# The front of a hybrid encoder: time steps projected turned, first states ahead of the gate tiles

### Which function is being tuned?

```python
proj = h @ w_in
z, xbc, dt_raw, u, gates = jnp.split(proj, SPLITS, axis=-1)
y_a = _ssd_branch(z, xbc, dt_raw, ...)      # dt = softplus(dt_raw + bias), decays by cumsum(dt * a)
y_b = _s5_branch(u, ...)                    # states of x_k = Abar x_(k-1) + Bbar u_k, both directions
g_a, g_b = jnp.split(gates, 2, axis=-1)
mix = jax.nn.sigmoid(g_a) * y_a + jax.nn.sigmoid(g_b) * y_b
h = _layer_norm(ALPHA * h + mix @ w_o, ln1_g, ln1_b)
aff = softmax(h @ w_router)                 # the router; then experts, then a second layer norm
```

### What does the change do?

The projection of the time steps leaves the ring of weight slices. Its 1024x48 weights and the router's are loaded into a spare buffer while u is projected; all ring slots are renumbered by one, so the first gate slice has its slot free after u tile 4 instead of tile 6. The time steps come out turned (48 rows of 512) behind the last u tile, and four transposes put them right. GpSimd adds the eight slices of the scaled router weights first, so their column sums take one matmul instead of eight. The first round's Toeplitz blocks and states go ahead of the first two gate tiles, which become fills of round 0, and the decay sums follow among these fills.

```diff
@@ -125,7 +125,6 @@
 def weight_slices():
 
     s = [("w_in", 0, KT, COL_U + P * U_SLICES[i], P * (U_SLICES[i + 1] - U_SLICES[i])) for i in range(3)]
-    s += [("w_in", 0, KT, COL_DT, 2 * HEADS)]
     s += [("w_in", 0, KT, c0 + 512 * n, 512) for n in range(2) for c0 in (COL_GA, COL_GB)]
...
-    FIRST_GATE = 4
+    FIRST_GATE = 3
...
-    fills_before = [EARLY + 3 * q for q in range(NQ)] + [FILLS]
-    fill_bank = lambda t: (4, 7)[(t - EARLY) % 3 % 2]
+    fills_before = [0] + [EARLY + 3 * q for q in range(1, NQ)] + [FILLS]
+    fill_bank = lambda t: (4, 7)[(t - EARLY) % 3 % 2 if t >= EARLY else t]
...
+        dt_rows = xraw0[0:2 * HEADS, 1, 2:2 + SEQ]
+        wr_sums = xraw0[:, 2, 2:2 + 7 * 2 * EXPERTS].rearrange("p (r k e) -> p r k e", r=2, k=7)
+        cum_turned = xraw0[0:TT * HEADS, 2, 2:2 + 2 * P]
+        w_dt = xraw0[:, 3, 2:2 + KT * 2 * HEADS].rearrange("p (k h) -> p k h", k=KT)
...
-                    return (s.u_ps, U_SLICES[i + 1]) if i < 3 else (s.dt_ps, 1)
+                    return s.u_ps, U_SLICES[i + 1]
...
-            slices(0, FIRST_GATE + 1)
+            slices(0, FIRST_GATE)
             sp.dma_start(w_r[:, 0], A["w_router"][0].rearrange("(k p) e -> p k e", p=P)).then_inc(s.wr_loaded, 16)
+            sp.dma_start(w_dt, A["w_in"][0].rearrange("(k p) n -> p k n", p=P)[:, :, COL_DT:COL_DT + 2 * HEADS]).then_inc(s.wr_loaded, 16)
+            slices(FIRST_GATE, FIRST_GATE + 1)
 
             sp.wait_ge(s.u_stored, 16 * (S5_W // P))
             for b in range(2):
@@ -666,9 +671,13 @@
                         [last(coarse[:, r, gs, :], FINE) for r in range(2)], s.tab_ready)
...
-            pool.wait_ge(s.wr_loaded, 16)
+            pool.wait_ge(s.wr_loaded, 32)
             n.link(pool.tensor_tensor(w_r[:, 1], w_r[:, 0], last(ln1_cols[:, 1], EXPERTS), ALU.mult))
             pool.tensor_tensor(w_r[:, 0], w_r[:, 0], last(ln1_cols[:, 0], EXPERTS), ALU.mult).then_inc(s.wr_scaled, 1)
+            pool.wait_ge(s.wr_scaled, 1)
+            n.link(pool.tensor_tensor(wr_sums[:, :, 3:7], w_r[:, :, 0:4], w_r[:, :, 4:8], ALU.add))
+            n.link(pool.tensor_tensor(wr_sums[:, :, 1:3], wr_sums[:, :, 3:5], wr_sums[:, :, 5:7], ALU.add))
+            pool.tensor_tensor(wr_sums[:, :, 0], wr_sums[:, :, 1], wr_sums[:, :, 2], ALU.add).then_inc(s.wr_scaled, 1)
 
...
-            act.wait_ge(s.dt_abs, 1)
-            f(w_end[:, :, :], w_end[:, :, :], ACT.Exp, scale=-1.0).then_inc(s.dt_exp, 1)
-            act.wait_ge(s.dt_exp, 1)
-            f(w_end[:, :, :], w_end[:, :, :], ACT.Ln, bias=ones[:, 0:1]).then_inc(s.dt_ln, 1)
-            act.wait_ge(s.broadcasts_loaded, 80)
-            f(a_neg, a_neg, ACT.Exp).then_inc(s.dt_ln, 1)
+            def time_step_exponents():
+                act.wait_ge(s.dt_abs, 1)
+                f(w_end[:, :, :], w_end[:, :, :], ACT.Exp, scale=-1.0).then_inc(s.dt_exp, 1)
+                act.wait_ge(s.broadcasts_loaded, 80)
+                f(a_neg, a_neg, ACT.Exp).then_inc(s.dt_ln, 1)
+                act.wait_ge(s.dt_exp, 1)
+                f(w_end[:, :, :], w_end[:, :, :], ACT.Ln, bias=ones[:, 0:1]).then_inc(s.dt_ln, 1)
...
+                if t == GATES + 2:
+                    act.wait_ge(s.cum_stored, 16)
                 f(xraw0[:, t - GATES, 2:2 + SEQ], ps[:, bank, :], ACT.Copy).then_inc(s.gate_copied, 1)
...
             input_blocks(0)
-            output_blocks(0)
-            gate(0, 0)
+            act.wait_ge(s.u_ps, S5_W // P + 1)
+            f(dt_rows, ps[0:2 * HEADS, 5, :], ACT.Copy).then_inc(s.u_copied, 1)
             act.wait_ge(s.rows_ps, 1)
-            n.done(f(logit_rows.rearrange("p r e -> p (r e)"), ps[:, 7, 0:2 * EXPERTS], ACT.Copy))
-            act.wait_ge(s.seg_ps, 1)
-            H = HEADS
-            seg = ps[:, 5, 0:16 * H].rearrange("p (k c h) -> p k c h", k=4, c=TT)
...
-            f(e_all, ps[:, 6, 0:8 * H].rearrange("p (c h) -> p c h", c=TT), ACT.Exp).then_inc(s.seg_exp, 1)
-            gate(1, 1)
-            act.wait_ge(s.seg_ps, 2)
-            f(y5[0:TT * H, 0:2 * P], ps[0:TT * H, 3, 0:2 * P], ACT.Copy).then_inc(s.seg_exp, 1)
-            act.wait_ge(s.seg_exp, 2)
-            act.dma_start(cum_dram.rearrange("d r q -> r d q"), y5[0:TT * H, 0:2 * P].rearrange("r (d q) -> r d q", d=2)).then_inc(s.cum_stored, 16)
+            n.done(f(logit_rows.rearrange("p r e -> p (r e)"), ps[:, 2, 0:2 * EXPERTS], ACT.Copy))
+
+            def segment_exponents():
+                H = HEADS
+                act.wait_ge(s.seg_ps, 1)
+                seg = ps[:, 5, 0:16 * H].rearrange("p (k c h) -> p k c h", k=4, c=TT)
+                f(e_cs[:, :, 0:H], seg[:, 0], ACT.Exp)
+                f(e_cs[:, :, H:2 * H], seg[:, 1], ACT.Exp)
+                f(w_end[:, :, 0:H], seg[:, 2], ACT.Exp)
+                f(w_end[:, :, H:2 * H], seg[:, 3], ACT.Exp)
+                f(e_all, ps[:, 6, 0:8 * H].rearrange("p (c h) -> p c h", c=TT), ACT.Exp)
+                f(cum.rearrange("p d c h -> p (d c h)"), ps[:, 5, 0:8 * H], ACT.Copy).then_inc(s.seg_exp, 1)
+
+            def sums_turned():
+                act.wait_ge(s.seg_ps, 2)
+                f(cum_turned, ps[0:TT * HEADS, 5, 0:2 * P], ACT.Copy).then_inc(s.seg_exp, 1)
+                act.wait_ge(s.seg_exp, 2)
+                act.dma_start(cum_dram.rearrange("d r q -> r d q"), cum_turned.rearrange("r (d q) -> r d q", d=2)).then_inc(s.cum_stored, 16)
...
-                if q == 0:
-                    act.wait_ge(s.cum_stored, 16)
-                else:
+                if q >= 1:
                     act.wait_ge(s.y5_stored, 16 * 2 * T * q)
...
+                if q == 0:
+                    output_blocks(0)
+                    time_step_exponents()
                 if 1 <= q < NQ - 1:
                     input_blocks(q + 1)
                 if q >= 1:
                     gelu(q - 1)
                 for t in range(fills_before[q], fills_before[q + 1]):
                     (gate if t < GATES else first_channels)(t, fill_bank(t))
-                    if q == 0 and t == fills_before[q] + 1:
+                    if t == 1:
+                        segment_exponents()
+                    elif t == 2:
+                        output_blocks(1)
                         input_blocks(1)
-                        output_blocks(1)
+                    elif t == 3:
+                        sums_turned()
                     elif 1 <= q < NQ - 1 and t == fills_before[q]:
...
-            w = slice_wait()
-            for c in range(TT):
-                for k in range(KT):
-                    r = mm(ps[:, 5, 48 * c:48 * c + 48], xT[:, k, P * c:P * c + P], w[:, k, 0:48], k == 0, k == KT - 1)
-            r.then_inc(s.dt_ps, 1)
+            pe.wait_ge(s.wr_loaded, 32)
+            for k in range(KT):
+                r = mm(ps[0:2 * HEADS, 5, :], w_dt[:, k, :], xT[:, k, :], k == 0, k == KT - 1)
+            r.then_inc(s.u_ps, 1)
+            pe.wait_ge(s.wr_scaled, 2)
+            mm(ps[:, 2, 0:2 * EXPERTS].rearrange("p (r e) -> p r e", r=2), ones, wr_sums[:, :, 0], True, True).then_inc(s.rows_ps, 1)
             gate_w = [None]
 
...
-            pe.wait_ge(s.u_copied, 6)
-            for t in range(2):
-                gate(t, t % 2)
-            pe.wait_ge(s.wr_scaled, 1)
-            for k in range(KT):
-                r = mm(ps[:, 7, 0:2 * EXPERTS].rearrange("p (r e) -> p r e", r=2), ones, w_r[:, :, k, :], k == 0, k == KT - 1)
-            r.then_inc(s.rows_ps, 1)
-            pe.wait_ge(s.da_ready, 1)
-            H = HEADS
-            for i, (m, c0) in enumerate(((m_le, 0), (m_ge, H), (m_gt, 0), (m_lt, H))):
-                mm(ps[:, 5, 96 * i:96 * i + 96].rearrange("p (c h) -> p c h", c=TT), m, da[:, :, c0:c0 + H], True, True)
-            mm(ps[:, 6, 0:8 * H].rearrange("p (c h) -> p c h", c=TT), ones, da, True, True).then_inc(s.seg_ps, 1)
+            def time_steps_turned():
+                pe.wait_ge(s.u_copied, S5_W // P + 1)
+                for c in range(TT):
+                    r = pe.transpose(ps[:, 7, 48 * c:48 * c + 48], dt_rows[:, P * c:P * c + P], ident[0:2 * HEADS, 0:2 * HEADS])
+                r.then_inc(s.dt_ps, 1)
+
+            def segment_sums():
+                H = HEADS
+                pe.wait_ge(s.da_ready, 1)
+                for i, (m, c0) in enumerate(((m_le, 0), (m_ge, H), (m_gt, 0), (m_lt, H))):
+                    mm(ps[:, 5, 96 * i:96 * i + 96].rearrange("p (c h) -> p c h", c=TT), m, da[:, :, c0:c0 + H], True, True)
+                mm(ps[:, 6, 0:8 * H].rearrange("p (c h) -> p c h", c=TT), ones, da, True, True).then_inc(s.seg_ps, 1)
+
+            def sums_turned():
+                pe.wait_ge(s.seg_exp, 1)
+                for d in range(2):
+                    r = pe.transpose(ps[0:TT * HEADS, 5, P * d:P * d + P], cum[:, d].rearrange("p c h -> p (c h)"), ident)
+                r.then_inc(s.seg_ps, 1)
 
...
-                if q == 0:
+                if q == 1:
                     pe.wait_ge(s.seg_exp, 2)
-                    pe.wait_ge(s.gate_copied, EARLY)
...
```

(32 more changed lines are left out.)

### What does the profiler show before the change?

One profiled execution on the slowest core, in us unless ns is written; L12 is line 12 of the kernel. 1 busy time (PEld: TensorE's weight loads), 2 busy tenths in 40 slices (PEclk: granted clock), 3 DMA queues, 4 the chain that ended last, 5 costly groups with the idle time before them and its releaser, 6 DMA issues.

```text
span 2068.4 us, 20135 instructions
## 1 busy us (share of the span) xinstructions
PE 1890.5 (91%) x8454; PEld 932.6 (45%) x8454; DVE 673.8 (33%) x1170; ACT 394.8 (19%) x708; POOL 289.7 (14%) x284
## 2 busy tenths in 40 slices
PE   8999999999999997999888989988988988988987
PEld 4656578566678753333323333333333333323332
DVE  6599869798865352001000000100100100100103
ACT  1434322289710031000000000000000000000001
POOL 1696533165300000000000000000000000000001
PEclk9899999999999998999999999999999999989999
DMA  5622313233333577999999999999999999999995
GB/s 145 140 81 72 117 55 113 76 123 122 108 145 111 217 301 293 404 428 435 431 432 431 431 432 431 432 431 431 432 430 432 431 431 432 430 431 432 431 423 239
DMA packets 78954, 638.16 MB, mean 309 GB/s; under 512 B 19932, under 2 KB 33680, under 8 KB 60816
## 3 DMA queue, kind: packets, MB, share of 16 engines
q1 hardware_dynamic: 66224, 628.99, 74.2%
q10 hardware_dynamic: 12640, 7.89, 1.3%
HBM read 626.98 MB, written 9.88 MB: 308 GB/s over the span
## 4 chain that ended last, share of the span: by engine, by line
PE 48%; DMA 39%; DVE 3%; ACT 1%; issue 1%; SPq 0%; DVEq 0%
PE ps L1134 47%; DMA arena<-in_w_e 39%; ACT arena L778 1%; DVE arena L1984 1%; ACT L778 0%; DVE arena L1981 0%; PE ps L1636 0%; PE ps L1245 0%; DVE arena L2306 0%; DVE arena L2271 0%; PE ps L1388 0%; DVE arena L2300 0%; DVE arena L2206 0%; DVE arena L2208 0%; PE ps L1524 0%
## 5 line engine op out<-in xcount | busy, mean ns | idle before, releaser
L1134 PE MATMUL ps<-arena 128*64 128x512 f32 (+9 forms) x7856 | 1814.9, 520 | 138.9 <-DMA arena<-in_w_e 122.5
L1134 PEld LDWEIGHTS ps<-arena 128*64 128x64 f32 (+2 forms) x7856 | 861.4, 159 | 1060.9 <-issue 863.9
L778 ACT ACTIVATE arena<-ps 128x512 f32<-128x512 f32 (+5 forms) x305 | 169.5, 581 | 1524.2 <-PE ps L1134 895.9
L2271 DVE TENSOR_TENSOR arena<-arena,ps 128x512 f32<-128x512 f32 (+1 forms) x48 | 30.1, 644 | 691.3 <-PE ps L1134 691.3
L770 POOL TENSOR_TENSOR arena<-arena 128x1024 f32<-128x1024 f32 x3 | 7.0, 2350 | 1348.9 <-ACT arena L778 1348.9
L2280 DVE TENSOR_TENSOR arena<-arena,ps 128x512 f32<-128x512 f32 x48 | 33.1, 690 | 402.3 <-PE ps L1134 402.3
L778 ACT ACTIVATE arena<-arena 128x128 f32<-128x128 f32 (+10 forms) x261 | 118.4, 509 | 97.6 <-DVE arena L1984 36.9
L778 ACT ACT_TABLE_LOAD x74 | 94.9, 1283 | 29.8 <-issue 24.7
L1984 DVE SCALAR_TENSOR_TENSOR arena<-arena 128x512 f32<-128x512 f32 x80 | 67.9, 849 | 2.8
L703 POOL TENSOR_TENSOR arena<-arena 128x768 f32<-128x768 f32 x16 | 28.4, 1778 | 82.8 <-DVE arena L2035 49.0
L1636 PE MATMUL ps<-arena 128*128 128x128 f32 x176 | 25.7, 295 | 7.0 <-DVE arena L2271 5.9
(11 more groups left out here) (220 smaller groups left out, 778.4 us busy)
## 6 DMA issues: line engine op xcount, KB each, us to landing
arena<-in_w_e SPq DMA_DIRECT2D x76, 5632.0 KB, 29.3
arena<-in_w_e SPq DMA_DIRECT2D x15, 2816.0 KB, 26.4
arena<-in_w_e SPq DMA_DIRECT2D x26, 1408.0 KB, 15.6
arena<-in_w_in SPq DMA_DIRECT2D x9, 2048.0 KB, 8.6
arena<-in_w_e SPq DMA_DIRECT2D x12, 1536.0 KB, 16.7
arena<-cumulative_scratch SPq DMA_DIRECT2D x16, 768.0 KB, 5.0
arena<-in_w_in SPq DMA_DIRECT2D x5, 1536.0 KB, 6.5
arena<-in_w_out_ssd SPq DMA_DIRECT2D x4, 1536.0 KB, 6.7
```

The source lines that it names most:

```text
L778: return act.activation(out, in_, func, **kw)
L1134: return pe.matmul(out, lhsT, rhs, start=a, stop=z)
L2271: tt(o, o, ps[:, 3 + i, 0:w], ALU.mult).then_inc(s.hid_ready, 1)
```

### How fast was the old version?

| what | value |
|---|---|
| time, median of 3 runs | 2069.79 us (2068.78 to 2072.78) |
| the profiled execution | 2070.14 us, its span 2068.4 us |
| TensorE busy, whole span | 1890.5 us (91%) |
| chain of waits, whole span | PE 48%, DMA 39%, DVE 3%, ACT 1% |
| first piece of the chain of waits | at 157.51 us, PE L1245 |
| granted TensorE clock, 62 to 70 us | 0.50 |
| granted TensorE clock, 92 to 96 us | 0.57 |

### What happened to the run time?

About level: a run takes 0.19% more time than it did.

The changed kernel took 2074.52 us (median of 17 runs, 2072.88 to 2078.29) against 2071.51 us (17 runs, 2068.78 to 2073.92) for the kernel before on the same chip: a ratio of 1.0019, with an interval of 1.0012 to 1.0026. The time lies inside the range and within 0.2% of the kernel before, but the difference is resolved, and it goes the other way than the changed stage does in the profiled pair.

The account below looks back on a forecast made before the run. TensorE was taken to bound the front from 57 us on. Savings on time steps, router and waits were set against a new wait for u and netted to nothing: 2069.5 us, no change, range 2064 to 2075.

Parts of the forecast that it names:

- What is won or lost before 157.5 us should reach the end whole.: From 157.5 to 319 us TensorE's matmuls are the chain of waits, and the expert weights load only after it.
- The time steps and the router: Early TensorE work: 64 records of 9.8 us become a 7.15 us tile; eight router sums become one, saving about 1.7 us.
- The new wait for u: Before the first states: u is back from memory at about 77 us, TensorE idles 10 us and its clock falls.
- The second round: Its start on TensorE: about 122 us instead of 119.50, 2.8 us late, summed from u's return, states, slow clock, gate tiles and sums.
- The wait of 2.23 us before the third round's states: At 157.51 us: falls away, since VectorE starts its recurrence some 7 us sooner.
- The net of the front: All gains and losses before 157.5 us together: nothing.

### Why the time came out within the range, and which step was wrong

**The main cause of the measured outcome.** The kernel became 0.19% (some 3 us) slower in a stage whose work the diff leaves as it was (only its weight slots are numbered anew), 300 us into the program. The change took 58 matmul records and 58 weight-load records out of TensorE's program. With that, a 16 KB packet of instructions no longer fell into the load of one xBC weight slice. The slice lands 7.7 us after its issue instead of 9.0, and GpSimd, which adds quarters of that slice for the products that follow, starts 11.75 us behind VectorE's first convolution instead of 13.1. In that place its sums hold up VectorE's convolutions by 13.3 us instead of 9.25. TensorE, which waits for VectorE, is released 3.92 us later, counted from that convolution, and idles 5.49 us instead of 1.61; its clock falls to half, which costs 2.1 us more. That makes 6.0 us, against a front that is 0 to 2.5 us sooner. Holding GpSimd's sums back by one wait took 5.6 us off the changed kernel, and had no effect on the old one that can be told from noise. Putting 126 instructions without work (waits for something long done) into TensorE's program brought the load's 9.0 us, the start at 13.07 us and the idle 1.61 us back in the changed kernel; putting 117 into the old one made them 7.7, 11.79 and 5.50 us there. That the number of TensorE's instructions moves the start of the sums, and with it the loss, is shown both ways. That the packet is what lengthens the load rests on eight traces: the load took 9.0 to 9.2 us in the three with the packet in it and 7.6 to 7.8 in the five without. No run moved the packet and left all else as it was.

**"What is won or lost before 157.5 us should reach the end whole."** This is the step that failed. It put the effect of the change on every stage behind 157.5 us at nothing, since it took all that lies between there and the expert weights for a chain of TensorE's matmuls. In the profiled pair the front had won 2.5 us at that point, and the end came 2.7 us later: the term that stood at nothing measured 6.0 us in the xBC stage, of which 0.8 were taken back before the end. The chain has places where TensorE waits for VectorE, and how long depends on when a load lands for GpSimd; one of them, 1.61 us at 352.91 us, stood in the trace before.

**The time steps and the router.** Forecast: 64 narrow records of 9.8 us become a tile of 7.15 us. The tile took 7.1 us. Eight router sums were to become one and save 1.7 us; their records went from 1.9 to 0.4 us. Both were right or nearly so.

**The new wait for u.** Forecast: u is back at about 77 us, TensorE idles 10 us, and its clock falls. Measured: u was there at 75.43 us after 9.74 us idle, and the granted clock was 0.50 from 70 to 78 us. This was right within 1.6 us: u's loads began 5.4 us sooner than before (59.23 instead of 64.66 us), where 3.7 us had been counted.

**The second round.** Forecast at 122 us (the terms add up to 122.3) instead of 119.50; it came at 119.25. The sum was oversized by some 3 us. 1.6 us of it is u's earlier return. Another 2.4 us is a cost counted twice: 2 us of slow clock were added to a time for the states (5.7 us) that had been read where most records already ran slowly (granted clock 0.57 from 92 to 96 us), and the two together, 7.7 us, measured 5.25 (75.43 to 80.68). The gate tiles and sums behind the states took 1.0 us more than forecast, which gave some of it back.

**The wait of 2.23 us before the third round's states.** Forecast to go; it went, and those states came 2.5 us sooner.

**The net of the front.** Forecast: nothing. The profiled pair says 2.5 us sooner, but the first convolution came at 298.48 and 296.94 us in two traces of kernels with the old front, and at 295.96, 297.22 and 297.80 in three with the new one: 0.7 us between the means, with a spread of 1.5 to 1.8 us. With GpSimd's sums held back alike in both kernels, the one with the new front was 0.11% faster, which is not resolved. So "nothing" may be right, and how much up to 2.5 us the front is worth stays open. The wait for u seems worth filling, though its price is not resolved either: with the sums held back and one gate tile put back ahead of the states the changed kernel became another 0.15% (3.1 us) faster, with intervals that overlap a little. The wait fell to 3.08 us, and the records behind it ran at full clock.

The predicted 2069.5 us was 5 us under the measured median. That the time still lies in the range, and the ratio so near 1, is luck: a front that came out as forecast or a little better met a loss behind it that was not in the sum at all.

### What carries over to other kernels?

A front that ends sooner is not a gain until each later place where TensorE waits for another engine has been read: find in the trace what sets the start of the engine that it waits for, and ask whether that start moves along. Where GpSimd's sums and VectorE's SBUF operations can meet, try fixing their order with a wait, rather than leave it to the landing of a load: here one wait was worth 5.6 us in the changed kernel, and nothing that can be told in the old one, where the load landed later. And when two builds differ in a stage that the diff doesn't touch, compare the DMA queues there, the instruction queue among them.

### What did the runs show of the hardware?

A load took longer wherever a packet of instructions lay among its packets. A 2 MB load took 9.0 to 9.2 us in the three traces in which a 16 KB packet lay among its packets, and 7.6 to 7.8 in the five without. The Trainium skill, "Runtime: NRT & Kernel Launch", section "Instruction fetch mechanics", says that an engine's instructions are refilled in blocks of 16 KiB by its own DMA queue, and that the cost is mostly hidden. The size agrees with the 1.10 MB in 67 packets of the kernel before. Whether TensorE waited for the packet no run here shows; from the load beside it the packet was not hidden.

GpSimd's sums seem to hold VectorE operation by operation, each for about the length of one sum: four convolutions beside sums of 2.65 us and their like take 8.68 us. If one of the four ran free in 0.78 us (3.12 / 4), that leaves 2.63 us for each of the other three; this is an estimate, since the view merges the four. Operations with an operand in PSUM stay at 0.68 beside the same sums. The Trainium skill, "SBUF — State Buffer", section "SBUF: two separate sides", states that the port pair which the two engines share is locked for a whole instruction, against a VectorE operation with two SBUF inputs. The trace agrees: 8.68 us for 3.12 with two SBUF inputs, and no change at 0.68 with one of them in PSUM. A TENSOR_SCALAR with one SBUF tensor was held too (2.59 us for 0.54); the same section of the Trainium skill has a mode of VectorE as its other condition, which no row here shows.

A wait that is already met is not free on TensorE: two became one instruction (234 waits took the page from 20135 to 20252 instructions), and 117 such instructions moved the first convolution by 4.5 us, from 298.48 to 302.99 us, where the fronts of equal kernels differ by 1.5 to 1.8 us.

How long TensorE idled does not alone decide whether it comes back at the lower clock. Behind 5.49 us of waiting the 96 records took 23.14 us at a granted clock of 0.50, and behind 1.61 us 21.04 at 1.00; behind 2.06 us they took 21.04 us in two kernels and 22.72, at 0.50 from 350 to 353 us, in a third.
